# Re-pipelining the state pre-pass of a hybrid streaming encoder layer: rings, phases, tables and the joint with tile 0

**Profile.** How to read it: one execution, slowest core, us unless ns; L and a number is a source line. 1 busy time by engine, 2 the same in 40 slices (tenths; PEclk the granted TensorE clock), 3 DMA queues, 4 the chain that set the end, 5 groups by cost and what they waited for, 6 DMA issues and landing times.

```text
span 4398.0 us, 72255 instructions; the slowest of 8 cores (4335.6 to 4398.0 us)
## 1 busy us (share of the span) xinstructions
PE 3939.1 (90%) x28740; PEld 2475.4 (56%) x28740; DVE 2160.0 (49%) x4819; ACT 1032.7 (23%) x1624; POOL 316.0 (7%) x412
## 2 busy tenths in 40 slices
PE   2566557599999999999999999999989999999997
PEld 1233333366666666665666666666656666666664
DVE  6174342675125666424841266663268313777612
ACT  4432333211113222210111132221011112333300
POOL 0000334400000000000000000000000000000000
PEclk8787778699999999999999999999999999999998
DMA  6656546667555555677975555557779665565554
GB/s 180 129 114 132 103 102 152 171 157 180 110 106 110 106 113 103 138 154 167 212 165 110 109 108 109 108 107 164 147 165 217 131 115 108 109 116 107 107 113 108
DMA packets 134604, 578.63 MB, mean 132 GB/s; under 512 B 36608, under 2 KB 39040, under 8 KB 100864
## 3 DMA queue, kind: packets, MB, share of 16 engines
q0 software_dynamic: 42192, 394.28, 48.0%
q1 hardware_dynamic: 64944, 170.53, 12.8%
q10 hardware_dynamic: 27136, 9.21, 1.1%
HBM read 932.95 MB, written 31.10 MB: 219 GB/s over the span
## 4 chain that ended last, share of the span: by engine, by line
PE 73%; DMA 13%; DVE 6%; ACT 3%; issue 2%; POOL 1%; ACTq 0%; SPq 0%; DVEq 0%; POOLq 0%
PE ps L577 35%; PE ps L576 35%; DMA MEM<-xpM 7%; DMA MEM<-xT 4%; PE ps L534 2%; ACT MEM L710 1%; DMA MEM<-ssmw 1%; DVE MEM L1661 1%; DMA MEM<-wu 1%; PE ps L614 0%; DMA MEM<-xpT 0%; PE ps L518 0%; PE ps L519 0%; DVE MEM L1476 0%; DVE MEM L1337 0%
## 5 line engine op out<-in xcount | busy, mean ns | idle before, releaser
L576 PE MATMUL ps<-MEM 128*128 128x356 bf16 (+2 forms) x11136 | 3368.8, 313 | 60.7 <-DVE MEM L1337 22.6
L577 PE MATMUL ps<-MEM 128*128 128x356 bf16 (+1 forms) x11136 | 3368.5, 315 | 0.0
L576 PEld LDWEIGHTS ps<-MEM 128*128 128x128 bf16 x11136 | 1092.8, 98 | 662.3 <-issue 68.4
L577 PEld LDWEIGHTS ps<-MEM 128*128 128x128 bf16 x11136 | 1076.5, 97 | 602.8 <-issue 1.4
L534 PE MATMUL ps<-MEM 128*128 128x512 bf16 x1536 | 383.2, 414 | 255.2 <-DMA MEM<-xpT 134.8
L948 ACT ACTIVATE MEM<-MEM,prm_s 128x712 f32<-128x712 f32 (+1 forms) x352 | 282.2, 827 | 736.8 <-DVE MEM L1616 442.4
L534 PEld LDWEIGHTS ps<-MEM 128*128 128x128 bf16 x1536 | 158.4, 105 | 466.6 <-issue 318.9
L1616 DVE TENSOR_TENSOR MEM<-ps,MEM 128x712 f32<-128x712 f32 (+3 forms) x440 | 247.0, 595 | 306.0 <-PE ps L577 306.0
L1756 POOL DMA_DIRECT2D MEM<-wpk x237 | 125.2, 528 | 3337.4 <-PE ps L577 3287.9
L1522 DVE TENSOR_TENSOR MEM<-ps,MEM 128x712 f32<-128x712 f32 (+1 forms) x96 | 86.7, 903 | 514.5 <-PE ps L577 514.5
L1537 DVE TENSOR_TENSOR MEM<-ps,MEM 128x712 f32<-128x712 f32 (+1 forms) x96 | 85.9, 895 | 417.2 <-PE ps L577 417.2
(11 more groups left out here) (158 smaller groups left out, 2010.9 us busy)
## 6 DMA issues: line engine op xcount, KB each, us to landing
MEM<-wpk POOLq DMA_DIRECT2D x186, 1536.0 KB, 11.7
MEM<-wpk POOLq DMA_DIRECT2D x48, 1408.0 KB, 11.8
MEM<-xpM SPq DMA_DIRECT2D x192, 256.0 KB, 4.0
MEM<-ssmw SPq DMA_DIRECT2D x24, 1280.0 KB, 10.1
MEM<-xpT POOLq DMA_DIRECT2D x48, 512.0 KB, 8.7
MEM<-xT SPq DMA_DIRECT2D x64, 356.0 KB, 7.6
MEM<-xT SPq DMA_DIRECT2D x8, 1424.0 KB, 29.9
yT<-MEM SPq DMA_DIRECT2D x32, 356.0 KB, 7.7
```

Of the source, the lines that this page charges most:

```text
L576: pe.matmul(K.psum[:, b:b + na], wr[:, off + 128 * k:off + 128 * k + 128], r[:, 0:na], start=k == 0, stop=k == nk - 1)
L577: m = pe.matmul(K.psum[:, b + 512:b + 512 + n - na], wr[:, off + 128 * k:off + 128 * k + 128], r[:, na:n], start=k == 0, stop=k == nk - 1)
```

**Old kernel.**

- three timed runs: 4385.45, 4879.63, 4987.67 us
- profiled execution: 4399.53 us, span 4398.0 us (slowest core, core 3; the others 4335.6 to 4379.7 us)
- busy share of the span: TensorE 90%, VectorE 49%, ScalarE 23%, GpSimd 7%
- TensorE's share of slices 1 to 8 of 40 (0 to about 880 us): 20% to 70%
- TensorE's share of slices 10 to 39: 90% and more

**Task.**

```python
def _layer(x, conv_buf, h_re, h_im, ffn_buf, lead, norm_mix_g, w_in, ...):
    hn = _rmsnorm(x, norm_mix_g)
    z = hn @ w_in                                   # 2048 -> 8192
    b_a, c_a, h_a, u_b, gate_a, gate_b = jnp.split(z, SPLITS, axis=-1)
    conv_out, new_conv_buf = _causal_dwconv(c_a * h_a, conv_buf, conv_a_w)
    out_a = b_a * conv_out
    y_b, new_re, new_im = _ssm_mixer(u_b..., h_re, h_im, lead, ...)   # h[t] = abar*h[t-1] + bbar*u[t];  y = Re(C h) + d*u
    y_b = jax.nn.gelu(y_b)
    out_b = y_b * jax.nn.sigmoid(y_b @ glu_w + glu_b)
    merged = jax.nn.sigmoid(gate_a) * (out_a @ proj_a) + jax.nn.sigmoid(gate_b) * (out_b @ proj_b)
    x = x + merged @ w_out
    up = _rmsnorm(x, norm_ffn_g) @ w_up             # 2048 -> 11264
    up, new_ffn_buf = _causal_dwconv(up, ffn_buf, ffn_conv_w)
    g, v = jnp.split(up + ffn_conv_b, 2, axis=-1)
    x = x + (jax.nn.silu(g) * v) @ w_down           # 5632 -> 2048
    return x, new_conv_buf, new_re, new_im, new_ffn_buf
```

**Modification.** It touches the pre-pass and its joint with tile 0 only; the three tiles' own code stays.

- x by rows arrives in 2 pieces of 1,024 columns in a ring of 3 (before: 4 of 512 in a ring of 2), and its squares are taken 3 blocks ahead (before 4). The norms of blocks are finished for 2 blocks at a time (before 4). The transposed x has a ring of 4 slots at the start and 3 later; tile 0's x has 4 slots (before 2).
- Six phases of 10, 10, 10, 10, 4 and 4 blocks. The states of phases 0 to 4 are spread over blocks 14 to 45; those of the last are put between the first three products of tile 0.
- Decay tables: powers to 32 are made once for all, VectorE makes one half of each table, GpSimd the other; chains of small operations are issued side by side and behind one wait. Tables reach TensorE at blocks 6, 8, 11, 13 (before 9, 11, 13, 15).
- The table KT is multiplied with 64 instead of 128 columns in each of its products. W1, W3 and KT tables are spread over blocks 18 to 37.
- Blocks 0, 1, 2 are one loop over k, and so are blocks 46 and 47. The norm of tile 0 is taken at block 42, and its normalised input is made during the last blocks. The first weight slots are released from within blocks 46 and 47.

```diff
-NPH = 4
-PHB = 12
-PHS = 6
+PHASES = [10, 10, 10, 10, 4, 4]
+PHASE0 = [0, 10, 20, 30, 40, 44]
+NPH = 6
+PHS = 5
...
+SPREAD = [(14, 20), (20, 30), (30, 40), (40, 44), (44, 46)]
+TBLOCK = (6, 8, 11, 13)
...
 def pre_plan(n):
     out = []
+    if n in TBLOCK:
+        out.append(('T', TBLOCK.index(n)))
+    for ph, (lo, hi) in enumerate(SPREAD):
+        if lo <= n < hi:
+            out += [('V', ph, q) for q in range(32 * (n - lo) // (hi - lo), 32 * (n - lo + 1) // (hi - lo))]
+    if 20 <= n < 36 and n % 2 == 0:
+        out.append(('M', (n - 20) // 2))
+    if 18 <= n < 34 and n % 2 == 0:
+        out.append(('A', (n - 18) // 2))
+    if 19 <= n < 35 and n % 2 == 1:
+        out.append(('B', (n - 19) // 2))
     return out
...
 def pe_mixer(K, w, pe, i):
     for j in range(8):
+        last = lambda lo, hi: [pe_states(K, w, pe, NPH - 1, q) for q in range(lo, hi)] if i == 0 and j == 0 else None
+        last(0, 4)
         pe_gemm(K, w, pe, ('u', i, j), i, 'u%d' % j, 16, hn, hnr, n, first=8 * ((nch + 1) // 2))
+        last(4, 11)
         gemm('c', j)
...
+        last(11, 18)
         gemm('h', j)
+        last(18, 32)
...
 def pe_program(K, w, pe):
     w.wait_ge(*K.T.at('v_ini', 'all'))
-    w.wait_ge(*K.T.at('v_pro', 'idb'))
-    for n in range(NBLK):
-        pe_pre(K, w, pe, n)
-    pe_norm(K, w, pe, ('mix', 0), TILE_COLS[0])
-    w.wait_ge(*K.T.at('a_pu', NBLK - 1))
-    for q in range(32):
-        pe_states(K, w, pe, NPH - 1, q)
+    for ns in [(0, 1, 2)] + [(n,) for n in range(3, NBLK - 2)] + [(NBLK - 2, NBLK - 1)]:
+        pe_pre(K, w, pe, ns)
+        if ns[0] == 42:
+            pe_norm(K, w, pe, ('mix', 0), TILE_COLS[0])
...
 def act_sum_squares(K, w, act, n):
-    for c in range(4):
-        p = 4 * n + c
-        w.wait_ge(*T.at('xm%d' % (p % 2), p))
-        act.activation(out=K.xM[p % 2], in_=K.xM[p % 2], func=AF.Square, accum_out=K.SSQ[:, n, c:c + 1]).then_inc(*T.inc('a_ss', p))
+    for c in range(2):
+        p = 2 * n + c
+        w.wait_ge(*T.at('xm%d' % (p % 3), p))
+        act.activation(out=K.xM[p % 3], in_=K.xM[p % 3], func=AF.Square, accum_out=K.SSQ[:, n, c:c + 1]).then_inc(*T.inc('a_ss', p))
...
 def act_pre(K, w, act, n):
-    if n + 4 < NBLK:
-        act_sum_squares(K, w, act, n + 4)
+    if n + 3 < NBLK:
+        act_sum_squares(K, w, act, n + 3)
+    if n == 43:
+        act_root(K, w, act, ('mix', 0), TILE_COLS[0], ('v_kt', 7))
+    for k in {44: range(0, 4), 45: range(4, 8), 46: range(8, 16)}.get(n, ()):
+        act_first_hn(K, w, act, k)
...
 def dve_tables(K, w, v):
+    P = Steps(K, w, v)
+    dve_decay_start(K, w, v, P)
+    dve_small_powers(K, w, v, P)
+    dve_decays(K, w, v, P, 0)
+    dve_decays(K, w, v, P, 1)
+    dve_input(K, w, v, P)
+    dve_decays(K, w, v, P, 2)
+    dve_decays(K, w, v, P, 3)
+    dve_rotations(K, w, v, P)
...
 def dve_states(K, w, v, ph, q):
-    v.tensor_tensor(out=K.VT[0], in0=V, in1=bt(1), op=ALU.mult).then_inc(*T.inc('v_v', 're', ph, q))
-    v.tensor_tensor(out=K.VT[1], in0=V, in1=bt(0), op=ALU.mult).then_inc(*T.inc('v_v', 'free', ph, q))
-    for ri in range(2):
-        w.wait_ge(*T.at('v_v', 'free' if ri else 're', ph, q))
-        m = v.tensor_reduce(out=K.SA[:, ri, q, :], in_=K.VT[ri].rearrange("p a s c -> p s a c"), axis=mybir.AxisListType.XY, op=ALU.add)
-    m.then_inc(*T.inc('v_v', 'sum', ph, q))
+    v.tensor_tensor(out=VT[:, :, 0], in0=V, in1=bt(1), op=ALU.mult)
+    v.tensor_tensor(out=VT[:, :, 1], in0=V, in1=bt(0), op=ALU.mult).then_inc(*T.inc('v_v', 'free', ph, q))
+    w.wait_ge(*T.at('v_v', 'free', ph, q))
+    v.tensor_reduce(out=K.SA[:, 2 * parts * q:2 * parts * q + 2 * parts], in_=VT.rearrange("p a o s c -> p (o s) a c"),
+                    axis=mybir.AxisListType.XY, op=ALU.add).then_inc(*T.inc('v_v', 'sum', no))
...
 def pool_program(K, w, pool):
     for n in range(NBLK):
-        if n > 2:
-            w.wait_ge(*T.at('mm', 'U', n - 3))
-        pool.dma_start(out=K.xT[n % 3], in_=K.d['xpT'][n]).then_inc(*T.inc('xt%d' % (n % 3), n, by=16))
+        if n > 3:
+            w.wait_ge(*T.at('mm', 'U', n - 4 if n < 7 else n - 3))
+        s = x_slot(n)
+        pool.dma_start(out=K.xT[s], in_=K.d['xpT'][n]).then_inc(*T.inc('xt%d' % s, n, by=16))
...
+        for c, at in ((0, 6), (1, 8), (2, 11), (3, 13)):
+            if n in (at, at + 1):
+                pool_decays(K, w, pool, c, n - at)
+        if 22 <= n < 38:
+            pool_w3(K, w, pool, (n - 20) // 2, n % 2)
+        for k in norm_squares(n - 3):
+            pool_sum(K, w, pool, k)
+        if n == NBLK - 2:
+            for k in range(4):
+                pool_hn(K, w, pool, k)
...
 def sp_program(K, w, sp):
-    for p in range(4 * NBLK):
-        if p > 1:
-            w.wait_ge(*T.at('a_ss', p - 2))
-        sp.dma_start(out=K.xM[p % 2], in_=d['xpM'][128 * (p // 4):128 * (p // 4) + 128, 512 * (p % 4):512 * (p % 4) + 512]).then_inc(*T.inc('xm%d' % (p % 2), p, by=16))
+    for n in range(NBLK):
+        for c in range(2):
+            p = 2 * n + c
+            if p > 2:
+                w.wait_ge(*T.at('a_ss', p - 3))
+            sp.dma_start(out=K.xM[p % 3], in_=d['xpM'][128 * n:128 * n + 128, 1024 * c:1024 * c + 1024]).then_inc(*T.inc('xm%d' % (p % 3), p, by=16))
```

More of the change, by code:

```diff
@@ L106, in load_no, with phase_of, norm_squares, x_slot @@
     return i * NSLAB + IPOS[name][0]
-def pre_plan(n):
[L112 to L118, removed]
-    out = []
[L120 to L125, removed]
-    return out
+def phase_of(n):
+    ph = max(p for p in range(NPH) if PHASE0[p] <= n)
+    return ph, n - PHASE0[ph]
+SPREAD = [(14, 20), (20, 30), (30, 40), (40, 44), (44, 46)]
+TBLOCK = (6, 8, 11, 13)
+def pre_plan(n):
+    out = []
+    if n in TBLOCK:
[9 more added lines that the diff above has]
+        out.append(('B', (n - 19) // 2))
+    return out
+def norm_squares(n):
+    return range(3 * (n - 36), 16 if n == 40 else 3 * (n - 35)) if 36 <= n <= 40 else ()
+def x_slot(n):
+    return 3 if n == 3 else n if n < 3 else (n - 1) % 3
 class Tally:
@@ L332, in memory_main @@
         assert o + 16 * NCH <= FT * n
-        self.XS = [q[:, 0:n] for q in self.RAW]
+        self.XS = [q[:, 0:n] for q in self.RAW] + ring(f, 42752, 2, n, 4)
         raw = lambda q, a: four(self.RAW[q][:, a * 4 * NCH:(a + 1) * 4 * NCH])
@@ L489, in pe_decays @@
     T = K.T
+    w.wait_ge(*T.at('v_pro', 'idb'))
     w.wait_ge(*T.at('v_pb', c))
-    for b in range(2):
+    for b in (1, 0):
+        if b == 0:
+            w.wait_ge(*T.at('g_pb', c, 1))
+        pb = (K.PB1 if b else K.PB0)[c % 2]
         for q in range(0, 8, 2):
@@ L510, in pe_tables @@
             m.then_inc(*T.inc('mm', *g))
[L511 to L520, removed]
@@ L523, in pe_pre @@
-def pe_pre(K, w, pe, n):
-    T = K.T
[L526 to L530, removed]
+    g = ('K', k)
+    w.wait_ge(*T.at('lcc', 0))
+    pe_take(K, w, g)
+    for j in range(8):
+        for ri in range(2):
+            m = pe.matmul(K.bank(g)[:, 64 * j:64 * j + 64], K.EA[:, ri, 128 * j:128 * j + 128], K.CC[:, ri, 64 * j:64 * j + 64],
+                          start=ri == 0, stop=ri == 1)
+    m.then_inc(*T.inc('mm', *g))
@@ L531, in pe_pre @@
+def pe_pre(K, w, pe, ns):
+    T = K.T
+    for n in ns:
+        w.wait_ge(*T.at('xt%d' % x_slot(n), n))
+        pe_take(K, w, ('U', n), 2)
     for k in range(16):
         w.wait_ge(*T.at('a_wu', k))
[L533 to L546, removed]
+        for n in ns:
+            b = 512 * K.B.place[('U', n)]
+            for hf in range(2):
+                m = pe.matmul(K.psum[:, b + 512 * hf:b + 512 * hf + 512], K.xT[x_slot(n)][:, 128 * k:128 * k + 128],
+                              K.WU[:, k, 512 * hf:512 * hf + 512], start=k == 0, stop=k == 15)
+            if k == 15:
+                m.then_inc(*T.inc('mm', 'U', n))
+        if k in (5, 11) and ns[-1] == NBLK - 1:
+            m.then_inc(*T.inc('wuf', k))
+    for n in ns:
+        for item in pre_plan(n):
+            if item[0] == 'V':
+                pe_states(K, w, pe, *item[1:])
+            elif item[0] == 'T':
+                pe_decays(K, w, pe, item[1])
+            elif item[0] == 'M':
+                pe_tables(K, w, pe, item[1])
@@ L736, in act_pre @@
             c = item[1]
-            for bb in range(2):
+            if c == 0:
+                w.wait_ge(*T.at('a_wu', 15))
+            for bb in (1, 0):
                 for q in range(0, 8, 2):
@@ L744, in act_pre @@
             act_tables(K, w, act, item[1])
-        elif item[1] == 1 and item[2] % 4 == 3:
-            act_ea(K, w, act, item[2] // 4)
-    if n == PHB + 8:
+        elif item[0] == 'B':
+            act_ea(K, w, act, item[1])
+    if n == 16:
         w.wait_ge(*T.at('v_pro', 'rt'))
@@ L750, in act_pre, with act_first_hn @@
             act.dma_start(out=K.d['ssmr'][j].rearrange("p (a r c) -> p a r c", a=2, r=4), in_=K.RT[:, :, 4 * j:4 * j + 4, :]).then_inc(*T.inc('wrt', 0, by=16))
[L751 to L756, removed]
+    for k in norm_squares(n):
+        if k == 0:
```

(206 more changed lines are left out.)

440 lines of the change are left out of this document (192 added, 248 removed).

**Forecast.** Once the row-load chain goes, DMA was to bound the pre-pass: 560 us for blocks plus 45 us behind them, 605 against 868, gaining 263 us with the remaining 3530 us unchanged; 4140 us expected, between 4070 and 4250.

**Effect.** Faster: a run takes 5.4% less time than it did.

| | before | after |
|---|---|---|
| runs compared | 4385.45 and 4398.77 us (4399.53 with the profile) | 4148.85, 4149.59, 4152.49 us |
| ratio after to before, 95% interval | | 0.9464 (0.9438 to 0.9490) |
| span of the profiled execution | 4398.0 us (core 3) | 4147.3 us (core 5; the others 4113.3 to 4139.2) |
| last matmul of the 48 blocks starts, median of 8 cores | 763.6 us | 584.2 us |

The change is faster by 5.4%, about 242 us (mean 4392.1 before, 4150.3 after).

What follows compares the result with a forecast made beforehand.

Steps and rivals of the forecast that it cites:

- A chain of landing and square on two row slots paces the blocks: Pre-pass blocks: each row piece of x takes about 3.1 us to land, then a 0.63 us square; ScalarE waits 301.5 us.
- the DMA engines are the next limit: Pre-pass blocks: two large queues, about 480 us with table stores, at an estimated 85% give some 560 us, 11.7 each.
- a load of VectorE in blocks 20 to 36: Pre-pass: VectorE stays below the DMA time on average, though dense in blocks 20 to 36, where tables and states meet.
- Behind the blocks 75 us shrink to 45 us: Joint with tile 0: early norm and last states between tile 0's first three products leave 45 us of 75 us.
- The 75 us: Behind the blocks, 793 to 868 us before the change: norm, normalised input and states were said to stand alone.
- What follows the pre-pass stays as it was, 3530 us: After the first 868 us: 3530 us at 90% TensorE and more, which the change leaves alone.
- the 263 forecast: Pre-pass and joint: tiles start in effect at 605 us against 868, a gain of 263 us.
- The path to a slower kernel that the forecast named: Pre-pass and joint: coupled engines make TensorE wait, 17 us a block, last states stall tile 0; 4420 us; slower: 0.03.

**Why the time came out near the forecast, and which terms of the sum failed.**

The main cause of the measured gain: ScalarE, which works in order, hardly stops inside the blocks of the pre-pass any more for two things. One was the load of x by rows, two slots of 512 columns: 301.5 us of waiting before, 55.4 us after. The other was its copy of the factor of each W1 and KT table in the very block in which VectorE made it: 103.2 us before, 12.8 us after. With the old row ring alone put back the kernel lost 137 of the 242 us; with the old table schedule alone, 59 us; with both, 226 us (4375.9 us, against 4394.3 for the kernel before on the same chip). The 18 us that remain are not in the pre-pass: one profiled execution of each shows them in the tiles, where the change gave a tile's x four slots instead of two (below). While ScalarE waits, a block's product keeps its PSUM banks and TensorE waits in its turn: with both put back, TensorE waited for ScalarE's scaling of the blocks' products for 285.3 us in the first 850 us, and in the changed kernel for 116.8 us in the first 640. In the first 805 us of the kernel before, TensorE was busy for 461.7 us and ScalarE for 280.2 us, with a DMA share of 0.60: nothing was full, and the stops of a lightly loaded engine set the pace.

The forecast went point by point:

- *A chain of landing and square on two row slots paces the blocks, and the deeper ring removes it.* Right, and shown from both sides: 137 us lost when the old ring is put back, 95 us gained when four slots of the old size are the only edit to the kernel before.
- *With that gone, the DMA engines are the next limit, at an estimated 85% of their time, 560 us to the last block.* Half right. The cost of the transfers was right (421 us for the two large queues, 431 us before), and DMA did fill up in places: its share was 0.97 in the first 64 us, 0.89 from 268 to 438 us and 0.78 over the whole 605 us. But the ring alone didn't lead there. With four row slots as the only edit, the last of the blocks' matmuls started at 691.4 us, with a DMA share of 0.66 over 700 us; ScalarE's stop for each table stood in between, 96.1 us there. The forecast named the tables only as a load of VectorE in blocks 20 to 36. It was the order in which ScalarE asked, with the spacing, and the change's schedule removed it without taking work off VectorE. In blocks 21 to 35 the changed kernel then ran near TensorE's own pace (161 of 170 us busy), and behind them at neither's (111 of 167 us, DMA share 0.61). The last of the blocks' matmuls started at 605 us on the slowest core, at 584.2 us in the median, not at 560.
- *Behind the blocks 75 us shrink to 45 us, 30 us of gain, by the early norm and the states laid between tile 0's products.* This step failed: the saving is there, but the forecast counted it beside 560 us for the blocks, as if the work moved into them cost nothing. From the last of the blocks' matmuls to the first output product of tile 0's SSM it took 109.5 us before and 80.4 us after (differences of medians), 29 us less. With norm, input and states all put back behind the blocks, the last of the blocks' matmuls started at 556.6 us, close to the forecast's 560, and that output product at 664.5 us against 664.6: the 28 us saved behind the blocks had been paid inside them. The kernel took 4134.0 and 4141.6 us in that form, and 4151.8 us with only the states and the input put back, against 4150.3. The moved work brought its waits along: loads of x for the norm took 11.7 to 13.5 us each in the chain of waits, where ScalarE could do nothing else. The 75 us had been misread as well. The last block runs from 793 to 800 us on that core, and tile 0's first product started at 847.5 us; 868 us is where the last piece of its input was made:

```profile
793.03 7.03 PE ps L534 x32
```

- *What follows the pre-pass stays as it was, 3530 us.* This step failed too, to the forecast's luck. From the first output product of tile 0's SSM to that of the last tile's last group, the slowest core of before (core 3) took 2512.3 us; all eight cores after took 2483.9 to 2484.7 us. The difference is 28 us. Before, x came into a tile through two slots. On four of the eight cores VectorE's wait for these loads reached TensorE (the profiled core and three others):

```profile
PE ps L576 <- DVE MEM L1337: 22.6, 2, 12.3
PE ps L576 <- DVE MEM L1337: 13.7, 4, 10.4
PE ps L576 <- DVE MEM L1337: 10.6, 1, 10.6
PE ps L576 <- DVE MEM L1337: 12.6, 1, 12.6
```

  These are cores 3, 1, 4 and 5, and just these took longer: 2512.3, 2501.9, 2495.5 and 2503.1 us, where the other four took 2483.7 to 2484.3. With four row slots as the only edit to the kernel before, a tile's x still had two slots; there the wait reached TensorE on three cores, and again just these three took longer (2495.1 to 2517.6 us). The four slots for tile 0's x are the same ring that tiles 1 and 2 use: VectorE's wait on it, 142.7 us before on core 3, is gone after, and in none of the eight kernels with four slots did it reach TensorE on any core. No run changed these slots alone, so the 28 us rest on this agreement of wait and time.

So the pre-pass and its joint gave 222.7 us on the slowest core (its first output product of the SSM at 684.7 us instead of 907.4), not the 263 forecast, and 28.0 us came from a place where none was forecast: 4398.0 - 222.7 - 28.0 = 4147.3 us. 4140 us was near because two misses had opposite signs. The gain meant was 5.9%, from 4398 us to 4140; measured were 5.4%.

The path to a slower kernel that the forecast named, GpSimd's loads of x tangled with its share of the tables, didn't show: moving that share to VectorE changed nothing that the times resolve (median 4151.4 us). The same holds for the old opening put back (4150.4 us).

On buffers, the Trainium skill (Trainium Kernel Development and Optimization, Best Practices) says to double-buffer so that DMA overlaps compute. This case's trace agrees with the aim, and shows that two slots can be too few: with two of 512 columns ScalarE waited 301.5 us, with four of them 48.8 us, with three of 1,024 columns 55.4 us. Two slots of 512 columns hold half a block, and each stop of ScalarE for something else starts the chain again with nothing ahead.

The Trainium skill (DMA: Bandwidth & Descriptors, Anatomy of one DMA) puts one transfer at about 2.0 us and its bytes over 436 GB/s, for the path issued from GpSimd; an estimate from that page is 2.6 us for a row piece of 256 KB and 3.2 us for 512 KB. The row pieces here are issued from SyncE; they took at least 3.0 us and 4.2 us, and 4.0 and 7.7 us in the median. The measurement decides: a ring must be sized by the landing time under load.

**What to carry to other kernels.**

In a software pipeline over in-order engines, look at the lightly loaded engines too, and list what each of them waits for inside one step: such a wait holds the banks and slots that it would have freed. Give such an engine a ring that holds at least a whole step of input, and let it take a result in the step after the one that makes it; here these two together, with a wider spacing of the tables, were worth 226 of 242 us, with no work removed. Before booking a gain for work moved out of a tail into a loop, ask whether the loop has room on the in-order engine that will wait for it, and prove it by moving it back. And when a ring is made deeper, list every later use of it: here the same slots also freed the slower cores of stops in the tiles.

**What the runs showed of the hardware.**

- TensorE's granted clock was higher where TensorE was busier: in the same window (268 to 438 us) it was 0.77 with TensorE busy for 105 us, and 0.93 with 161 us; the two levels behind such a mean are 1.2 and 2.4 GHz. A matmul of 512 columns took 414 ns in the mean before and 399 ns after, and the 1,536 of them kept TensorE busy for 383.2 and 365.3 us. They are the same instructions, so these 18 us are an estimate of what the higher clock gave; no run tried it apart.
- Landing times were longer with more loads in flight: a row piece of 256 KB landed in 4.0 us in the median with two slots and in 5.2 us with four slots; one of 512 KB in three slots took 7.7 us, at most 21.9 us.
